# Placing the two halves of the normalised tokens 128 bytes behind a multiple of 512 in SBUF

### What does this kernel compute?

```python
h = rms_norm(x, mix_norm)
z = jnp.einsum("btd,de->bte", h, w_in)
(a_b, a_c, a_u, q, k, v, f_logit, c_val, c_gate, g_a, g_b, g_c) = split_columns(z)
y_a = (a_b * causal_depthwise_conv(a_c * a_u, conv_a)) @ w_out_a
y_b = forgetting_attention(q, k, v, log_sigmoid(f_logit + b_forget)) @ w_out_b
y_c = silu(layer_norm(causal_depthwise_conv(c_val * sigmoid(c_gate), conv_c) + bias)) @ w_out_c
x = x + (sigmoid(g_a) * y_a + sigmoid(g_b) * y_b + sigmoid(g_c) * y_c) @ w_o
x = x + memory_cross_attention(rms_norm(x, xattn_norm), rms_norm(mem, mem_norm), w_xq, w_xkv, w_xo)
x = x + swiglu_ffn(rms_norm(x, ffn_norm), w_gate_up, w_down)
out = rms_norm(x, final_norm)
```

### What was edited?

Fillers move `h_a` and `h_b` by 128 bytes in each partition. A filler of 32 floats (128 bytes) stands ahead of `h_a`; one of 96 floats (384 bytes) stands at the head of the tensors that share the room of `h_b`, so that they begin at a multiple of 512 bytes again; and one of 96 floats behind `h_b` does the same for all that follows. `dead`, a view through which rows of a bias are loaded into columns of `h_b` no longer needed, moves with the shared room, and begins 384 bytes behind `h_b`. No instruction, wait, size or order is changed.

```diff
             mem_t = sb("mem_t", [P, KD, 2, N_MEM], R32, scope=s1)
             raw_mid = sb("raw_mid", [P, 4, T], scope=s1)
+        sb("quarter", [P, 32])
         h_a = sb("h_a", [P, KD, 2, HALF], R32)
         with ExitStack() as s5:
+            sb("to_512_again", [P, 96], scope=s5)
             with ExitStack() as s10:
                 dead = sb("dead", [P, KD, 2, HALF], scope=s10)
...
             n_t = sb("n_t", [P, KD, 2, P], R32, scope=s5)
         h_b = sb("h_b", [P, KD, 2, HALF], R32)
+        sb("three_quarters", [P, 96])
```

### Where does the old version spend its time?

The page is one execution under the profiler, slowest core; times in us unless marked ns, Lnnn a source line. Parts: engine busy times, 40 slices in busy tenths (PEclk is TensorE's granted clock), DMA queues, the critical chain, the costliest instruction groups (busy, mean ns, idle before and its releaser), DMA issues.

```text
span 577.9 us, 9363 instructions; the slowest of 8 cores (576.1 to 577.9 us)
## 1 busy us (share of the span) xinstructions
PE 567.5 (98%) x3700; PEld 500.3 (87%) x3700; DVE 463.8 (80%) x743; ACT 332.7 (58%) x421; POOL 30.8 (5%) x60
## 2 busy tenths in 40 slices
PE   8999999999999999999999999999999999999995
PEld 6999899999999999989989898887749987888884
DVE  3877697894994893958949998999777779999994
ACT  4878344633443543236335346969556668877884
POOL 2131100100000100100101010000000000000000
PEclk9999999999999999999999999999999999999999
DMA  8943544813713813425525669999999969999960
GB/s 243 309 130 95 158 146 151 271 56 114 251 38 95 242 71 104 149 74 151 181 74 180 171 210 305 346 336 335 326 323 360 327 214 317 333 337 316 330 214 36
DMA packets 34573, 121.64 MB, mean 210 GB/s; under 512 B 4753, under 2 KB 4913, under 8 KB 34514
## 3 DMA queue, kind: packets, MB, share of 16 engines
q1 hardware_dynamic: 32112, 116.67, 62.7%
q0 software_dynamic: 2128, 3.96, 2.4%
q10 hardware_dynamic: 290, 0.42, 0.2%
HBM read 120.36 MB, written 0.66 MB: 209 GB/s over the span
## 4 chain that ended last, share of the span: by engine, by line
PE 93%; DVE 4%; DMA 1%; issue 1%; ACT 1%; DVEq 0%; ACTq 0%
PE ps L456 29%; PE ps L710 20%; PE ps L423 17%; PE ps L440 7%; PE ps L515 5%; PE ps L437 4%; PE ps L832 2%; PE ps L813 2%; PE ps L977 2%; DMA xin<-x 1%; PE ps L729 1%; DVE xn L511 1%; PE ps L939 1%; DVE w_lo L401 1%; PE ps L670 1%
## 5 line engine op out<-in xcount | busy, mean ns | idle before, releaser
L401 DVE TENSOR_TENSOR w_lo<-w_raw,w_hi 128x1024 fp32r<-128x1024 f32 x116 | 138.1, 1219 | 13.9 <-ACT w_hi L394 13.6
L394 ACT ACTIVATE w_hi<-w_raw 128x1024 fp32r<-128x1024 f32 (+1 forms) x117 | 119.7, 1050 | 23.1 <-PE ps L440 14.6
L710 PE MATMUL ps<-w_hi,h_b 128*128 128x256 f32 x384 | 70.7, 284 | 0.0
L440 PE MATMUL ps<-h_b,w_hi 128*128 128x260 f32 (+1 forms) x256 | 61.9, 318 | 0.0
L710 PEld LDWEIGHTS ps<-w_hi,h_b 128*128 128x128 f32 x384 | 60.4, 192 | 0.0
L456 PE MATMUL ps<-w_hi,n_t 128*128 128x512 f32 x176 | 56.8, 393 | 0.0
L710 PE MATMUL ps<-w_lo,h_b 128*128 128x256 f32 x192 | 54.3, 283 | 0.0
L710 PE MATMUL ps<-w_hi,h_a 128*128 128x256 f32 x256 | 46.9, 284 | 0.0
L525 DVE TENSOR_TENSOR kk<-ps,kk 128x1024 fp32r<-128x1024 f32 x8 | 9.8, 1219 | 45.7 <-ACT kk L522 45.7
L437 PE MATMUL ps<-h_b,w_lo 128*128 128x130 f32 (+1 forms) x256 | 43.7, 253 | 0.0
L1473 DVE SCALAR_TENSOR_TENSOR u_acc<-u_pad,par,u_acc 128x128 f32<-128x128 f32 x120 | 41.8, 349 | 0.0
(11 more groups left out here) (256 smaller groups left out, 1263.3 us busy)
## 6 DMA issues: line engine op xcount, KB each, us to landing
w_raw<-wt SPq DMA_DIRECT2D x121, 512.0 KB, 6.3
raw_mid<-wt SPq DMA_DIRECT2D x36, 512.0 KB, 11.5
raw_more<-wt SPq DMA_DIRECT2D x28, 512.0 KB, 13.8
raw_early<-wt SPq DMA_DIRECT2D x13, 512.0 KB, 10.2
xin<-x SPq DMA_DIRECT2D x8, 512.0 KB, 11.7
raw_late<-wt SPq DMA_DIRECT2D x7, 512.0 KB, 12.0
raw_last<-wt SPq DMA_DIRECT2D x6, 512.0 KB, 11.8
row<-rows POOLq DMA_DIRECT2D x3, 512.0 KB, 9.7
```

Source lines behind the costliest of these rows:

```text
L394: act.activation(hi, source, ACT.Copy).then_inc(w_hi_done, 1)
L401: eng.tensor_tensor(lo, source, hi.bitcast(F32), ALU.subtract).then_inc(w_lo_p if by_pool(n) else w_lo_v, 1)
L440: last = pe.matmul(both, w[HI][:, block], moving(kd), start=(kd == 0), stop=(kd == KD - 1))
L710: last = pe.matmul(o, x(kd)[a], both_tiles(n, b, kd), start=(kd == 0 and a == b), stop=(kd == KD - 1 and a == LO))
```

### What were the times without the change?

| | us |
|---|---|
| time, median of 3 runs | 579.1 (578.88 to 579.25) |
| the profiled execution's own time | 579.66 |
| its span on the slowest core | 577.9 (8 cores: 576.1 to 577.9) |
| TensorE matmuls busy | 567.5 (98%) |
| TensorE weight loads busy, beside the matmuls | 500.3 (87%) |
| VectorE busy | 463.8 (80%) |
| ScalarE busy | 332.7 (58%) |

### Did it help?

About level: a run takes 0.26% more time than it did.

The changed kernel takes 580.99 us, the one before 579.44 us on the same chips (medians of 20 runs each): ratio 1.0026, 95% interval 1.0017 to 1.0035. It is slower by about 1.5 us, a quarter of a per cent. The profiled execution took 581.51 us, with a span of 579.7 us on the slowest core. The spans of the other seven lie between 577.4 and 578.5 us, and all eight before between 576.1 and 577.9: the median of the eight went from 576.9 to 578.0 us.

The account below looks back on a forecast made before the run. The prediction took TensorE to bound the kernel wherever the change acts. Its sum was 579.1 us with nothing to take off or add, so it forecast 579.0 us, range 574.0 to 583.0.

Parts of the forecast that it names:

- Where the change acts: Lines reading h_a or h_b, about half of the span: TensorE bounds the kernel there, holding 93% of the chain ending last.
- The moving side: Matmuls with h_a or h_b as moving operand: no effect expected, since branch A and n_t matmuls take the same.
- The stationary side: Line 710 (values and queries) and the gates, h as stationary operand: no comparison pair in the trace, nothing taken off or added.
- fixed cost: In the values, 120 ns per 256-column matmul against 107 at 2.4 GHz: the 13 ns looked fixed per matmul, not a collision.
- what might be given back: Line 710, some 960 matmuls: if the 13 ns were a read collision, 12.5 us less, 566.6 us; faster by over 0.2%: 0.3.
- The way to slower: Line 710, 960 matmuls: weight loads behind the multiple take 4 ns longer, adding 3.8 us, 582.9 us; slower by over 0.2%: 0.27.

### Why was the prediction wrong?

The prediction was 579.0 us, no change, with a chance of 0.27 for slower. The kernel took 580.99 us against 579.44, slower by a quarter of a per cent. The time lies in the range given, 574 to 583 us; the direction was missed. That the time came out so near is luck: a loss of 2.6 us and a gain of 1.4 us, neither of them in the forecast's sum, nearly cancelled.

**The main cause.** The change slowed the 512-column matmuls that read the tokens `h` by 5 ns each and sped up the 256-column ones by 1 ns each, because it moved the tokens against the weights in SBUF. Two reads of TensorE work side by side: the running matmul streams its moving operand, and 2 to 4 ns behind its start, by the records, the load of the next stationary operand begins. The rate of the matmuls depends on how the tokens lie to the weights in a partition; offsets of 256 and of 512 bytes gave the distances of 0 (227 and 120 ns), so it goes by the offset modulo 256 bytes as far as it was tried. With the tokens alone moved by 128 bytes the 512-column matmuls on them start every 232 ns in place of 227 (480 of them, +2.55 us), the 256-column ones every 119 ns in place of 120 (1,120 of them, -1.38 us). With tokens and weights both moved by 128 bytes the distances were 227 and 120 ns again and the time that of before (ratio 0.9999); with the weights alone moved the same 5 to 6 ns came back (ratio 1.0030), also on later products, whose operands the change had not moved (400 to 406 and 401 to 408 ns in two such groups). That it is the place of one to the other is therefore shown. Another engine or a DMA is not needed for it: the matmuls of the keys that ran while no other engine and no DMA was at work went from 227 to 232 ns too (446 and 528 of them). That the two reads meet in the same part of memory is only argued: the run with only the low weights moved slowed the matmul ahead of them and the one behind, and did not say which read meets which.

**Where the change acts.** The prediction said that TensorE bounds the kernel where `h_a` and `h_b` are read, and its sums take a change of rate there as coming through in full. Right: the sum over matmul starts grew by 1.33 us and the median span by 1.1.

**The moving side.** Here the step failed: "I expect nothing from the moving side". It compared branch A, a convolution branch whose operand begins 504 bytes behind a multiple of 512, with `n_t`, which begins at one, and found 309 against 308 ns and 248 against 252. The readings are right, but they could not carry the step, for two reasons. First, 504 bytes is 8 short of a multiple, so with a period of 256 the pair compared two nearly equal places and not 0 with 128. Second, it has 260 and 130 columns. The long shape, 512 columns, had no such pair in the trace and was taken to be alike. It was the one that grew: the keys, with `h` as moving operand, from 227 to 232 ns, +1.8 us. The short shapes hardly moved even where the change took them through half a period: branch A, now at 120 modulo 256, and branch C, another convolution branch, which began 384 bytes behind a multiple of 512 and now begins at one, lost 0.1 us each from start to start (all branches together 0.24 us). A null found in one shape, at nearly the same place, was carried over to another.

**The stationary side.** That there was nothing to take off or add here rested on the 13 ns above the 107 of a 256-column matmul being a fixed cost, because the distance was steady. That failed as well. The 13 ns are not fixed: they are 12 with the tokens 128 bytes off and 6 to 7 with the tokens 64 bytes off, where the values started every 113 ns and the sum over all matmul starts was 4.5 us less than before. Steadiness was no sign of a fixed cost: at 64 bytes the distances are nearly as steady, 113 to 117 ns from the tenth to the ninetieth percentile, at a lower value. The prediction did name this cost as what might be given back, 12.5 us for all of it; at 128 bytes 1.2 us came on the 960 matmuls it named, at 64 bytes 5.8. And the gates, stationary `h` with 512 columns, lost 0.7 us, for which the sum had no term. Between these two shapes the sign goes by the number of columns and not, as the prediction divided it, by which operand `h` is: with 256 columns and `h` moving 160 matmuls gained 0.1 us, with 512 columns both roles lost.

**The way to slower.** It was priced as 4 ns more for each weight load of the 960 matmuls of values and queries, 3.8 us. The 4 ns had no row behind it. Those matmuls got faster by 1.3 ns; the loss came from 480 matmuls of another shape at 5.3 ns. The term was of the right order and on the wrong matmuls.

**Two ports, and lines of 16 bytes.** The Trainium skill, "SBUF — State Buffer", section "A bandwidth-pool intuition that's wrong (but worth ruling out)", gives TensorE a second, independent read port for weight loads. If independent means that the two reads never slow each other, the place of one to the other would be free; the runs measured 5 ns for each 512-column matmul, and the measurement decides. The Trainium skill, "SBUF — State Buffer", section "Specifications (TRN2)", gives cachelines of 16 bytes. Offsets of 64 and 128 bytes are both multiples of 16, so that rule alone would let neither matter; the distances of 113, 119 and 120 ns in the values say otherwise.

### What carries over to other kernels?

Where TensorE is busy all the time, the place of a matmul's two operands to each other in a partition is a setting like any other: here three fillers were worth +0.3% with the tokens 128 bytes off and about -0.8% with them 64 bytes off (the latter run once). Look at it by shape and by the distance between starts, not by the mean time; a gain in one shape and a loss in another nearly cancelled, and a shape with few columns said nothing of one with many. A null counts only for the offset it was taken at: 504 bytes was nearly a whole period. To test such a thing, move both operands together, each alone, and by a whole period: four small runs separate the address from the distance.

### What did the runs show of the hardware that was not expected?

- TensorE's rate at full clock depends on the distance of its operands modulo 256 bytes: for 256 columns with `h` stationary 120 ns at 0 and 256, 119 at 128, 113 at 64; for 512 columns with `h` moving 227, 232 and 229 ns, with `h` stationary 227, 232 and 233 ns at 0, 128 and 64 (medians).
- Moving only the low weights by 128 bytes, which one matmul of every three reads, cost 2.9 us in the sum from start to start, where 1.4 had been expected for a third of the matmuls: the matmuls next to them slow down too.
- At 128 bytes the distances are no longer even: in the values they run from 115 to 122 ns (tenth to ninetieth percentile) where before both were 120.
- Where the granted clock was 0.88 to 0.91 the same offset left the median distance of the 512-column matmuls on `n_t` at 262 ns; at full clock, with only the low weights moved, their mean distance grew by 5 ns, from 230.3 ns.
